# A decoder layer on one core: the output projection in three passes on split parts, residual rows kept in DRAM

## What was changed

In the output stage w_out and each tile of mT are split into a high part (ScalarE) and a low part (VectorE), and the product is taken as high x high, low x high and high x low. The residual rows go through a ring of three tiles, are stored in DRAM, and are loaded again, in two halves, into weight slots that the last experts no longer need; the combine reads them there. To make room, only one slot of each kind is allocated and filled during the output stage; the other two and three are filled at the start of routing. The square's scratch output is now h2.

```diff
@@ stage_output
+        wo_hi = sb("wo_hi", [P, KT, D], F32R)
+        wo_lo = sb("wo_lo", [P, KT, D], F32R)
+        m_hi = sb("m_hi", [P, 2, KT, P], F32R)
+        m_lo = sb("m_lo", [P, 2, KT, P], F32R)
+        xs = sb("x_ring", [P, X_RING, D])          # X_RING = 3
@@ sync
             for t in range(TT):
+                sy.wait_ge(x2_set, t + 1)
+                sy.dma_start(g.x2[t * P:(t + 1) * P, :], xs[:, t % X_RING, :]).then_inc(x2_stored[t % 2], 16)
                 sy.wait_ge(h2_set, t + 1)
+                if 1 <= t <= TT - X_RING:
+                    sy.wait_ge(x2_stored[(t - 1) % 2], 16 * ((t - 1) // 2 + 1))
+                    load_x(t - 1 + X_RING)
                 sy.dma_start(g.h2[t * P:(t + 1) * P, :], h2[:, t % 2, :]).then_inc(h2_stored[t % 2], 16)
                 if t == 0:
                     load_route_constants(sy, g, m)
-                elif t <= W13_SLOTS:
-                    load_up(sy, g, m, t - 1, t - 1, m.w13_in[t - 1])
-                    load_down(sy, g, m, t - 1, t - 1, m.w2_in[t - 1])
-                elif t <= W2_SLOTS:
+                elif t <= W2_FIRST:                 # W13_FIRST, W2_FIRST = 1, 1
+                    if t <= W13_FIRST:
+                        load_up(sy, g, m, t - 1, t - 1, m.w13_in[t - 1])
                     load_down(sy, g, m, t - 1, t - 1, m.w2_in[t - 1])
@@ tensor: project(t)
+                pe.wait_ge(m_high, t + 1)
+                pe.wait_ge(m_low, t + 1)
                 for k in range(KT):
-                    pe.wait_ge(w_in[k], 16)
+                    if t == 0:
+                        pe.wait_ge(wo_high, k + 1)
                     for h in range(2):
-                        ins = nc.tensor.matmul(ps[:, 2 * (t % 2) + h, :], m.mT[:, k, t * P:(t + 1) * P],
-                                               wout[:, k, h * HALF:(h + 1) * HALF], start=(k == 0), stop=(k == KT - 1))
+                        nc.tensor.matmul(o(h), m_hi[:, t % 2, k, :], wo_hi[:, k, cols(h)], start=(k == 0), stop=False)
+                    for h in range(2):
+                        nc.tensor.matmul(o(h), m_lo[:, t % 2, k, :], wo_hi[:, k, cols(h)], start=False, stop=False)
+                    if t == 0:
+                        pe.wait_ge(wo_low, k + 1)
+                    for h in range(2):
+                        ins = nc.tensor.matmul(o(h), m_hi[:, t % 2, k, :], wo_lo[:, k, cols(h)], start=False,
+                                               stop=(k == KT - 1))
@@ scalar
+            def split_m(t):
+                if t >= 2:
+                    act.wait_ge(summed, t - 1)
+                nc.scalar.activation(m_hi[:, t % 2, :, :], m.mT[:, :, t * P:(t + 1) * P], ACT.Copy).then_inc(m_high, 1)
+
+            split_m(0)
+            for k in range(KT):
+                act.wait_ge(w_in[k], 16)
+                nc.scalar.activation(wo_hi[:, k, :], wout[:, k, :], ACT.Copy).then_inc(wo_high, 1)
+            split_m(1)
             for t in range(TT):
+                if t + 2 < TT:
+                    split_m(t + 2)
                 act.wait_ge(x2_set, t + 1)
@@ vector
+            def rest_m(t):
+                dve.wait_ge(m_high, t + 1)
+                if t >= 2:
+                    dve.wait_ge(summed, t - 1)
+                nc.vector.tensor_tensor(m_lo[:, t % 2, :, :], m.mT[:, :, t * P:(t + 1) * P], m_hi[:, t % 2, :, :],
+                                        ALU.subtract).then_inc(m_low, 1)
+
+            rest_m(0)
+            for k in range(KT):
+                dve.wait_ge(wo_high, k + 1)
+                nc.vector.tensor_tensor(wo_lo[:, k, :], wout[:, k, :], wo_hi[:, k, :], ALU.subtract)\
+                  .then_inc(wo_low, 1)
+            rest_m(1)
+            dve.wait_ge(small_in, 48)
             residual(0)
             for t in range(TT):
+                if t + 2 < TT:
+                    rest_m(t + 2)
                 if t + 1 < TT:
                     residual(t + 1)
@@ stage_route
+        @block.sync
+        def _(sy):
+            for e in range(W2_FIRST, W2_SLOTS):
+                if e < W13_SLOTS:
+                    load_up(sy, g, m, e, e, m.w13_in[e])
+                load_down(sy, g, m, e, e, m.w2_in[e])
@@ stage_experts, sync, after the last weights
+            for h in range(2):
+                sy.wait_ge(main["lo_set"], UNITS * (N_EXP - 2 + h))
+                sy.dma_start(x2_tiles(m, h), g.x2[h * HALF:(h + 1) * HALF, :].rearrange("(t p) d -> p t d", p=P))\
+                  .then_inc(m.x2_in[h], 16)
@@ stage_combine
+        x2 = lambda t: x2_tiles(m, 2 * t // TT)[:, t % (TT // 2), :]
@@ stage_combine, vector
             def add(t):
+                dve.wait_ge(m.x2_in[2 * t // TT], 16)
                 dve.wait_ge(y_in[t % BUF], 32 * (t // BUF + 1))
```

More of the change, by code:

```diff
@@ L1676, in _ @@
             dve.wait_ge(merged, 4 * TURNS + PRIME)
+X_RING = 3
 def stage_output(nc, g, m):
@@ L1688, in stage_output @@
         one_row = sb("one_row_o", [1, P])
-        square = sb("square_o", [P, D])
         ss = sb("ss", [P, TT, 3])
@@ L1699, in stage_output @@
         h2_stored = [sem(f"h2_stored{s}") for s in range(2)]
+        x2_stored = [sem(f"x2_stored{s}") for s in range(2)]
+        wo_high, wo_low, m_high, m_low = (sem(n) for n in ("wo_high", "wo_low", "m_high", "m_low"))
         block = ctx.enter_context(nc.Block())
@@ L1703, in _, with load_x @@
         def _(sy):
+            def load_x(t):
+                sy.dma_start(xs[:, t % X_RING, :], g.x[t * P:(t + 1) * P, :]).then_inc(x_in[t], 16)
             for t in range(2):
-                sy.dma_start(m.x2[:, t, :], g.x[t * P:(t + 1) * P, :]).then_inc(x_in[t], 16)
+                load_x(t)
             for dst, src in ((gffn[:], g.gffn), (wrt[:], g.w_rt), (brt[:], g.b_rt)):
                 sy.dma_start(dst, src).then_inc(small_in, 16)
-            for t in range(2, TT):
-                sy.dma_start(m.x2[:, t, :], g.x[t * P:(t + 1) * P, :]).then_inc(x_in[t], 16)
+            for t in range(2, X_RING):
+                load_x(t)
             for t in range(TT):
+                sy.wait_ge(x2_set, t + 1)
+                sy.dma_start(g.x2[t * P:(t + 1) * P, :], xs[:, t % X_RING, :]).then_inc(x2_stored[t % 2], 16)
                 sy.wait_ge(h2_set, t + 1)
+                if 1 <= t <= TT - X_RING:
+                    sy.wait_ge(x2_stored[(t - 1) % 2], 16 * ((t - 1) // 2 + 1))
+                    load_x(t - 1 + X_RING)
                 sy.dma_start(g.h2[t * P:(t + 1) * P, :], h2[:, t % 2, :]).then_inc(h2_stored[t % 2], 16)
@@ L1721, in _ @@
                 sy.wait_ge(h2_stored[s], 16 * TT // 2)
+                sy.wait_ge(x2_stored[s], 16 * TT // 2)
         @block.tensor
@@ L1727, in project @@
                     pe.wait_ge(x2_set, t - 1)
+                o = lambda h: ps[:, 2 * (t % 2) + h, :]
+                cols = lambda h: slice(h * HALF, (h + 1) * HALF)
+                pe.wait_ge(m_high, t + 1)
+                pe.wait_ge(m_low, t + 1)
                 for k in range(KT):
-                    pe.wait_ge(w_in[k], 16)
+                    if t == 0:
+                        pe.wait_ge(wo_high, k + 1)
                     for h in range(2):
-                        ins = nc.tensor.matmul(ps[:, 2 * (t % 2) + h, :], m.mT[:, k, t * P:(t + 1) * P],
-                                               wout[:, k, h * HALF:(h + 1) * HALF], start=(k == 0), stop=(k == KT - 1))
+                        nc.tensor.matmul(o(h), m_hi[:, t % 2, k, :], wo_hi[:, k, cols(h)], start=(k == 0), stop=False)
[6 more added lines that the diff above has]
+                                               stop=(k == KT - 1))
                 ins.then_inc(summed, 1)
@@ L1767, in _ @@
         def _(act):
+            def split_m(t):
[7 more added lines that the diff above has]
+            split_m(1)
             for t in range(TT):
+                if t + 2 < TT:
+                    split_m(t + 2)
                 act.wait_ge(x2_set, t + 1)
-                nc.scalar.activation(square[:], m.x2[:, t, :], ACT.Square, accum_out=ss[:, t, 0:1]).then_inc(squared, 1)
+                if t >= 2:
+                    act.wait_ge(h2_stored[t % 2], 16 * (t // 2))
+                    act.wait_ge(turned, 2 * (t - 1))
+                nc.scalar.activation(h2[:, t % 2, :], xs[:, t % X_RING, :], ACT.Square, accum_out=ss[:, t, 0:1])\
+                  .then_inc(squared, 1)
                 act.wait_ge(squared, t + 1)
@@ L1783, in _ @@
             nc.vector.memset(one_row[:], 1.0).then_inc(row_set, 1)
-            dve.wait_ge(small_in, 48)
             def residual(t):
@@ L1789, in residual @@
                 b = 2 * (t % 2)
-                nc.vector.tensor_tensor(m.x2[:, t, :], ps[:, b:b + 2, :].rearrange("p a n -> p (a n)"), m.x2[:, t, :],
-                                        ALU.add).then_inc(x2_set, 1)
+                x = xs[:, t % X_RING, :]
+                nc.vector.tensor_tensor(x, ps[:, b:b + 2, :].rearrange("p a n -> p (a n)"), x, ALU.add)\
+                  .then_inc(x2_set, 1)
+            def rest_m(t):
```

(45 more changed lines are left out.)

## What the kernel has to compute

```python
# x: (1, 1024, 1024) float32
merged = sigmoid(gate_a) * (o_a @ w_proj_a) + sigmoid(gate_b) * (o_b @ w_proj_b)
x  = x + merged @ w_out              # the stage that is changed
h2 = rms_norm(x, g_ffn)
x  = x + hier_moe(h2, ...)           # 32 experts, top-2 inside the top-1 group
return rms_norm(x, g_final)

# hier_moe, per expert:
hid = silu(xb @ e_w1[e]) * (xb @ e_w3[e])
y   = (hid @ e_w2[e]) * gate
```

## The kernel as it stood

| | |
|---|---|
| median of 3 runs | 1879.24 us (1878.65 to 1879.72) |
| the profiled execution | 1879.58 us, its span 1877.8 us |
| TensorE matmul busy | 1700.9 us, 91% |
| TensorE weight load busy | 1132.3 us, 60% |
| VectorE busy | 869.7 us, 46% |
| ScalarE busy | 690.7 us, 37% |
| GpSimd busy | 291.8 us, 16% |
| mean granted TensorE clock | 0.943 of full speed |
| DMA traffic | 213.17 MB, mean 114 GB/s |

### Its profile

One profiled execution on the slowest core, in us unless ns is written; L12 is line 12 of the kernel. 1 busy time (PEld: TensorE's weight loads), 2 busy tenths in 40 slices (PEclk: granted clock), 3 DMA queues, 4 the chain that ended last, 5 costly groups with the idle time before them and its releaser, 6 DMA issues. The chain is left out here.

```text
span 1877.8 us, 31190 instructions
## 1 busy us (share of the span) xinstructions
PE 1700.9 (91%) x13060; PEld 1132.3 (60%) x13060; DVE 869.7 (46%) x1567; ACT 690.7 (37%) x1194; POOL 291.8 (16%) x177
## 2 busy tenths in 40 slices
PE   7899999999897999899999999999998499999970
PEld 3357667666683447567666666665456367767750
DVE  2435546464543043778886111111111667666636
ACT  3324244342413011667776110110111266665632
POOL 0012112021120030000001111110000124434413
PEclk9999999999987999899999999999998599999995
DMA  3000010100002153970001311101350189999917
GB/s 147 18 35 2 2 38 3 38 2 2 26 3 95 34 123 91 323 250 1 2 2 40 118 34 56 38 29 70 109 212 34 65 311 350 370 373 370 372 74 279
DMA packets 44119, 213.17 MB, mean 114 GB/s; under 512 B 10980, under 2 KB 17508, under 8 KB 33252
## 3 DMA queue, kind: packets, MB, share of 16 engines
q1 hardware_dynamic: 32468, 186.10, 27.5%
q0 software_dynamic: 11520, 25.19, 3.7%
HBM read 197.09 MB, written 49.81 MB: 131 GB/s over the span
## 5 line engine op out<-in xcount | busy, mean ns | idle before, releaser
L330 PE MATMUL ps_recur<-hT,wr 128*128 128x512 f32 x384 | 181.9, 611 | 12.2 <-DVE bk L881 9.6
L2287 DVE TENSOR_TENSOR we_lo<-w,we_hi 128x1024 fp32r<-128x1024 f32 x128 | 148.6, 1220 | 29.8 <-ACT we_hi L2203 29.8
L2203 ACT ACTIVATE we_hi<-w 128x1024 fp32r<-128x1024 f32 x128 | 125.0, 1050 | 28.5 <-PEq L100 23.9
L1671 DVE TENSOR_TENSOR sg<-ps_merge,sg 128x1024 f32<-128x1024 f32 x16 | 19.6, 1225 | 228.6 <-ACT sg L1642 228.6
L330 PEld LDWEIGHTS ps_recur<-hT,wr 128*128 128x128 f32 x384 | 69.2, 193 | 83.4 <-issue 82.5
L1140 PE MATMUL ps_proj<-hT,wr 128*128 128x512 f32 x256 | 112.4, 602 | 7.9 <-ACTq L1182 7.9
L1731 PE MATMUL ps_out<-hT,mT 128*128 128x512 f32 x256 | 114.4, 607 | 4.2 <-PEq L100 4.2
L2075 PE MATMUL ps_exp<-w,hidT 128*128 128x512 f32 x256 | 115.4, 593 | 1.2 <-ACT hidT L2213 1.2
L1656 POOL TENSOR_TENSOR wg_lo<-wr,wg_hi 128x1024 fp32r<-128x1024 f32 x16 | 41.5, 2620 | 476.6 <-ACT wg_hi L1636 476.6
L1642 ACT ACTIVATE sg<-ps_merge 128x1024 f32<-128x1024 f32 x16 | 16.4, 1024 | 246.1 <-PE ps_merge L1614 246.1
L808 POOL TENSOR_TENSOR moff<-mt,lvl 128x512 f32<-128x512 f32 x40 | 57.8, 1467 | 273.6 <-ACT mt L682 171.6
(11 more groups left out here) (325 smaller groups left out, 3170.1 us busy)
## 6 DMA issues: line engine op xcount, KB each, us to landing
w<-in_w SPq DMA_DIRECT2D x32, 2048.0 KB, 11.2
w<-in_w SPq DMA_DIRECT2D x32, 1024.0 KB, 11.2
y_rows<-in_zeros SPq DMA_DIRECT2D x47, 512.0 KB, 23.7
wr<-in_w_tiles SPq DMA_DIRECT2D x8, 1024.0 KB, 4.8
wr<-in_w_tiles SPq DMA_DIRECT2D x4, 1536.0 KB, 6.9
hT<-in_xT SPq DMA_DIRECT2D x8, 512.0 KB, 6.9
wr<-in_w_tiles SPq DMA_DIRECT2D x8, 512.0 KB, 3.6
wab<-in_w_ab SPq DMA_DIRECT2D x8, 512.0 KB, 3.6
```

What stands on the lines that cost most here:

```text
L330: ins = nc.tensor.matmul(ps[:, 6 + h, :], m.wr[:, t, k * P:(k + 1) * P], m.hT[:, k, half(h)], start=(k == 0), stop=(k == KT - 1))
L2203: nc.scalar.activation(both(w_hi[ring][:]), both(raw_unit(s, u)), ACT.Copy).then_inc(q["hi_set"], 1)
L2287: v.tensor_tensor(both(w_lo[ring][:]), both(raw_unit(s, u)), both(w_hi[ring][:]), ALU.subtract)\
```

## Expected

TensorE was taken to set the pace where the change acts. 22 us less 2.5 (first split), 10 (gaps) and 3 (clock) gave 6 to 7 us saved, so 1873 us, range 1867 to 1879.5.

## Timing with the edit

The edit hardly moved the run time (-0.24%).

| | before | after |
|---|---|---|
| median | 1879.09 us (12 runs, 1877.16 to 1879.86) | 1874.59 us (12 runs, 1870.14 to 1876.35) |
| ratio after/before | | 0.9976, 95% interval 0.9967 to 0.9985 |
| the profiled execution, its span | 1879.58, 1877.8 us | 1874.17, 1872.4 us |
| mean granted TensorE clock | 0.943 | 0.938 |
| DMA traffic | 213.17 MB | 221.58 MB |

The changed kernel is 4.5 us faster, 0.24%. Its mean clock is lower, a first hint of where a part of the saving went.

A forecast was written before the change was run, and what follows sets the result against it.

The forecast's parts named there:

- The projection takes 22 to 23 us less: Output stage, w_out projection on TensorE: 384 split matmuls in 91 to 92 us instead of 114.4, 22 to 23 us less.
- The split of tile 0 delays the stage by 2.5 us: Start of the output stage: ScalarE (1.05 us) and VectorE (1.22 us) must split tile 0 first, 2.5 us.
- Four gaps of 1.6 us and one of 3.2, 10 us in all: Output stage: TensorE waits for late splits, 1.6 us at four tiles and 3.2 at tile 3, 10 us.
- The 3.2 us gap brings the clock down, the 1.6 us gaps probably don't; 3 us in all: TensorE in the output stage: clock falls after the 3.2 us gap, 1.5 to 2 us; 3 us in all.
- The rest costs nothing: Remaining splits hidden; seven loads moved into routing (7 MB, about 20 us) and returning residual rows add nothing.
- the slow clock at the start of the stage: Output stage, new projection: 3 us for the slow clock at its start, added to 88 us of matmuls.
- the evidence named: TensorE in the experts: after 2.42 us of idleness a pair took 1.19 us against 0.62.
- The strongest case for the other side: Output stage: all five gaps halve the clock, 3.3 us lost each, 16 in all, leaving 1881 us; slower given 0.05.

## Afterwards

### Why the prediction was right in its size and wrong on the clock

The forecast was 1873 us, 6 to 7 us faster. Measured are 1874.59 us and 4.5 us faster, ratio 0.9976 (0.9967 to 0.9985).

The main cause of the outcome: the three passes on split parts take about 22.7 us off TensorE, and 16.8 of them are given back (9.1 of idle time and 7.7 of slow clock), because the split of each tile from tile 3 on stands, on ScalarE and VectorE, behind work that waits for TensorE. TensorE idles in five gaps and runs its first matmuls after each at half clock. With the splits moved ahead of those waits, and nothing else changed, the kernel took 1858.36 us, by the medians 20.5 us less than before the change and 16.2 less than with it; its trace shows 16.7 us less over these five tiles, with no gap and the clock at 1.00.

Point by point:

- *The projection takes 22 to 23 us less.* It does. At full clock the float32 product of a tile took 13.7 us (32 matmuls at 0.43 us); in three passes it takes 10.9 us (24 pairs at 0.453 us), 2.8 less for each of 8 tiles, 22.7 us. With the gaps gone a tile took 14.03 us against 16.85, the same 2.8.
- *The split of tile 0 delays the stage by 2.5 us.* It was 2.4: TensorE idles 6.62 us at the start instead of 4.23.
- *Four gaps of 1.6 us and one of 3.2, 10 us in all.* They were 1.51 and 3.03 us, 9.1 in all. The order of the instructions on ScalarE and VectorE and the durations of the split operations gave them to within 0.2 us each.
- *The 3.2 us gap brings the clock down, the 1.6 us gaps probably don't; 3 us in all.* This is the step that failed. All five gaps of the profiled execution brought the granted clock to 0.50. The products behind them took 12.35 to 12.47 us instead of 10.9, so 1.5 us each and 7.7 us in all. Filling the same gaps with extra matmuls, the splits as late as ever, gave 1868.53 us, 6.1 less than the changed kernel, and the clock stayed at 1.00.
- *The rest costs nothing.* With the projection in one pass, and the residual rows' trip through DRAM and the moved weight loads kept, the kernel took 1879.02 us against 1878.81 (ratio 0.9994 to 1.0013).
- One difference was not in the sum: the slow clock at the start of the stage was taken as 3 us before and after. Over tiles 0 to 2 it cost 3.2 us before (44.35 us against 96 matmuls at 0.4288 us) and 2.0 after (34.64 us against 72 pairs at 0.4535 us), 1.2 us less. This is no effect of the change that the runs show: with the projection in one pass and only the moves kept, the same float32 matmuls lost 1.7 us there (42.84 us), so this loss differs by more than 1.2 us from one execution to the next.

Summed as measured in the two profiled executions: 22.7 less 2.4, 9.1 and 7.7, plus 1.2, is 4.7 us, against 4.8 in the traces' output stage and 4.5 in the medians. That the medians agree to 0.2 us is chance, since single executions of the changed kernel lie between 1870.14 and 1876.35 us. The forecast of 6.5 came near in part by luck: it underrated the clock after the gaps by 4.7 us and was 2.9 us too cautious elsewhere, 0.7 in the matmuls, 0.9 in the gaps, 0.1 in the first split and, by chance of the execution, 1.2 in the slow start.

Why the 1.6 us gaps were misjudged: the evidence named was one gap of 2.42 us that had brought the clock down. It says nothing of shorter gaps, and no other reason is given for sparing them. The trace of the kernel before held gaps of the length in question, in its recurrence stage (TensorE's timeline):

```profile
170.37 1.98 PE L356 MATMUL ps_recur<-mix_r,heads 128*128 128x512 f32 x4
173.97 2.38 PE L330 MATMUL ps_recur<-hT,wr 128*128 128x512 f32 x5 [1.62 <-DVE bk L881]
...
241.94 2.00 PE L394 MATMUL ps_recur<-ident,bk 64*128 64x64 f32 x32 [0.38 <-ACT moff L718]
245.58 1.97 PE L404 MATMUL ps_recur<-ident,mix_r 64*64 64x64 f32 x32 [1.64 <-ACT an L661]
```

Stretches with the first gap and behind the second (stretch, its length, busy time by engine, granted clock, DMA share, GB/s):

```profile
171.00:178.00 7.00, 5.38 (x14) 2.19 (x13) 3.35 (x5) 4.47 (x4) 0.00 (x0) 1.00 0.01 2
...
245.58:248.00 2.42, 2.42 (x36) 2.30 (x38) 0.88 (x2) 1.23 (x3) 0.00 (x0) 0.51 0.00 0
```

The first gap lies between products of 512 columns and the clock stays at 1.00; the second, as long, lies between products of 64 columns and the clock is at 0.51 right behind it. So the length of a gap alone doesn't decide, and what stands around it is a likely part of it: in the changed kernel 3.15 us of transposes and 36-column products come right before each of the 1.51 us gaps. Those alone don't do it: in the kernel before, and with the splits moved ahead, the same small products run without a gap and the clock stays at 1.00. No run kept such a gap and changed only the work around it, so this last part is not shown by an experiment.

The Trainium skill, "TensorE: Matmul & The Clock Gate", section "Part 1: The HAM clock gate", says that "the default state is throttled, and activity releases the throttle", and its table there has two levels, 1.2 and 2.4 GHz. This case agrees: the rows show 1.00 and 0.50, and values between them only where a stretch holds both, and filling the gaps with 512-column matmuls kept the upper level. The same page of the Trainium skill, section "Wait — 56ns, not 53.3ns?", puts back-to-back matmuls of 512 columns at 215.7 ns at the upper level; the matmuls here, where each has its own weight load, follow each other every 227 ns at full clock. By that figure of the Trainium skill the 384 matmuls would take 82.8 us, an estimate; by the measured spacing it is 87.1, and the measurement decides.

The strongest case for the other side, that every one of the five gaps halves the clock and costs 3.3 us, as much as the start of the stage, was half right: every gap did halve the clock, but each fall cost 1.5 us. The 1881 us that was put to it also doesn't come out of its own terms: 22 to 23 us less 2.5, 10 and 16 is 6 us slower, about 1885 us. With the 7.7 us that the five falls really cost, in place of the 3 allowed, the forecast's own sum would have been 22 less 2.5, 10 and 7.7, about 1877 us.

### What to carry to other kernels

When a faster product needs a preparation by other engines, look up where in their in-order streams it stands: behind a wait for TensorE's own latest result it can open a gap for each tile, though the operation is short: here 1.05 us on ScalarE and 1.22 us on VectorE opened 1.51 us. Price such a gap as its idle time plus what the clock takes after it, here 1.5 us of idleness and 1.5 us of clock, which together ate the whole 2.8 us that a tile had gained; putting the preparation ahead of that wait, which the double buffer already allowed, gave back 16 us. To judge whether a gap will cost clock, look in the trace for gaps of the same length with the same kind of work around them, and allow for both outcomes where they differ. Read such gains from the starts of the work, tile by tile, not from busy sums.

### What the runs showed of the hardware that was not expected

- An idle gap of 1.51 us on TensorE, after 3.15 us of transposes and 36-column products, was enough to bring the granted clock from 1.00 to 0.50, four times out of four in the profiled execution; the same small products with no gap, or with the gap filled by seven 512-column matmuls, left it at 1.00.
- Four gaps of 1.62 us with 512-column matmuls right before and after them, and one of 1.88 us with such matmuls after it, left the clock at 1.00 in the traces of all five kernels. One gap of 1.39 us, also between 512-column matmuls (those before it on 64 rows), left it at 1.00 in four of the five traces and brought it to 0.50 in the fifth, so the same code can come out either way.
- How long the slow stretch lasts differs: about 3 us of matmuls after the 3.03 us gap (from 1344.78) and 4 us after the 6.62 us gap at the start of the stage (from 1306.07), against some 6.2 us at the start of the stage in the kernel before (from 1304.38) and 3.1 us for the same float32 matmuls in the kernel with only the moves.
- The DMA engines took 7 MB of weights in the routing stage and 8 MB of traffic for the residual rows without moving the time by a measurable amount (1879.02 against 1878.81 us, ratio 0.9994 to 1.0013).
